# Mixture-of-experts block on one core: the down bias as gates times bias rows, added once to the output sums

### What is the reference?

```python
def moe_ffn(h, p):
    logits = (xt @ p['w_router'] + p['b_router']).astype(F32)
    top_val, top_idx = lax.top_k(logits, TOP_K)
    gates = jax.nn.softmax(top_val, axis=-1).astype(h.dtype)
    ...
    def expert_block(args):
        e, x_b = args
        gu = x_b @ w_gu[e] + b_gu[e]
        gate = jnp.minimum(gu[..., ::2], SWIGLU_LIMIT)
        up = jnp.clip(gu[..., 1::2], -SWIGLU_LIMIT, SWIGLU_LIMIT)
        return ((up + 1.0) * (gate * jax.nn.sigmoid(SWIGLU_ALPHA * gate))) @ w_dn[e] + b_dn[e]
    ...
    y = jnp.zeros((T + 1, D), yb.dtype).at[slot_tok].add(yb * slot_g[:, None])[:T]
```

### What was edited?

The bias of the down product leaves the passes. Each output sum starts as gates times bias rows: two products of 32 by 128 gates with 32 by 512 bias rows for each of the two token tiles, in f32, which VectorE copies into `YT`. `B3`, `BR` and `T3` are made for gate-up alone, and two pieces of the arena (`BD`) take the down rows by two transfers of their own. `SELD` goes, with its selection in each pass. The down product begins with its first weight product in place of a bias product, and the first expert is added like all others.

```diff
+        BD = [area(a, 512)[0][0:EXPERTS, :] for a in (512, 1536)]
...
             pool.wait_ge(st_ready, 18)
-            pool.dma_start(BR[0:96, :], moe_bias).then_inc(bias_in, 16)
+            pool.dma_start(BR[0:96, 0:2 * D], moe_bias[:, 0:2 * D]).then_inc(bias_in, 16)
+            pool.wait_ge(block_used, OUT_AT + OUT_BLOCKS)
+            for half in range(2):
+                at = 2 * D + half * 512
+                pool.dma_start(BD[half], moe_bias[0:EXPERTS, at:at + 512]).then_inc(bias_in, 16)
...
                 def combine(E, i, wide, n):
                     kept = PTES[(i - 1) % 2]
                     pe.wait_ge(yb_ready, E + i)
-                    if n == 0 and not (isinstance(E, int) and E + i < 2):
-                        pe.wait_ge(comb_read, E * 2 + (2 * i - 2))
+                    if n == 0:
+                        if isinstance(E, int) and E + i < 2:
+                            pe.wait_ge(base_step, 4)
+                        else:
+                            pe.wait_ge(comb_read, E * 2 + (2 * i - 2))
...
                     mm(ps[0:96, 4, 5 * TURNS:6 * TURNS], C("pick"), TO[:, :], start=True, stop=True).then_inc(pe_step, 1)
+                    base(0)
+
+                def base(n):
+                    if n:
+                        pe.wait_ge(base_step, 2)
+                    else:
+                        pe.wait_ge(bias_in, 48)
+                    for half in range(2):
+                        last = mm(ps[:, 6 + half, :], TT[0:EXPERTS, 2 + n, :], BD[half], start=True, stop=True)
+                    last.then_inc(base_step, 1)
...
-                        for half in range(2):
+                        for half in range(2 if chooser is not None else 0):
                             c = column + half * 512
                             mm(put(half), chooser[0:96, 0:P if wide else CAP], B3[0:96, c:c + 512], start=True, stop=False)
...
-                                          start=False, stop=(kq == 1 and k == 3))
+                                          start=(chooser is None and kq == 0 and k == 0), stop=(kq == 1 and k == 3))
...
                     gather(E, i + 1, ahead)
+                    if first:
+                        base(1)
...
-                    pe.wait_ge(seld_ready, E + (i + 1))
-                    products(4 if wide else 5, hidden, SELD, 2048, 8, None, turned)
+                    products(4 if wide else 5, hidden, None, None, 8, None, turned)
...
-                A(T3[0:96, :], BR[0:96, :], ACT.Copy).then_inc(bias_cut, 1)
+                A(T3[0:96, 0:2 * D], BR[0:96, 0:2 * D], ACT.Copy).then_inc(bias_cut, 1)
...
-                v.tensor_tensor(BR[0:96, :], BR[0:96, :], T3[0:96, :], ALU.subtract).then_inc(bias_cut, 1)
+                v.tensor_tensor(BR[0:96, 0:2 * D], BR[0:96, 0:2 * D], T3[0:96, 0:2 * D], ALU.subtract).then_inc(bias_cut, 1)
...
+                def base(n):
+                    dve.wait_ge(base_step, 2 * n + 1)
+                    v.tensor_copy(YT[:, n, :], ps[:, 6:8, :].rearrange("p b n -> p (b n)")).then_inc(base_step, 1)
...
-                    used = E * EXPERT_BLOCKS + (MOE_AT + i * EXPERT_BLOCKS)
                     n = 512 if wide else 256
-                    dve.wait_ge(block_used, used)
-                    select(SELD, C("pick")[0:96, 0:1] if first else PICK[0:96, column(E, i)], seld_ready)
...
                             onehot([SLOT[:, m, column(E, i + 1)] for m in range(2)], E, i + 1, ahead)
+                            if first:
+                                base(0)
+                    if first:
+                        base(1)
```

More of the change, by code:

```diff
@@ L365, in bass_two_blocks @@
         TU, SGM = xf[:, 0:512], xf[:, 512:1024]
-        SELG, SELD = xf[:, 1024:1088].bitcast(BF16), xf[:, 1088:1152].bitcast(BF16)
+        SELG = xf[:, 1024:1088].bitcast(BF16)
+        BD = [area(a, 512)[0][0:EXPERTS, :] for a in (512, 1536)]
         XS = xf[:, 1152:1664]
@@ L427, in bass_two_blocks @@
         xs_ready, xs_turned = sem("xs_ready"), sem("xs_turned")
-        selg_ready, seld_ready, clipped, sigm_ready, glu_done = (sem(n) for n in ("selg_ready", "seld_ready", "clipped", "sigm_ready", "glu_done"))
+        selg_ready, base_step, clipped, sigm_ready, glu_done = (sem(n) for n in ("selg_ready", "base_step", "clipped", "sigm_ready", "glu_done"))
         comb_done, comb_read, pt_turned, pte_ready = (sem(n) for n in ("comb_done", "comb_read", "pt_turned", "pte_ready"))
@@ L2305, in select, with add_expert @@
                     v.tensor_scalar(dst[0:96, :], C("ones")[0:96, :], chosen, None, ALU.mult).then_inc(done, 1)
-                def add_expert(E, i, n, added, start=False):
+                def base(n):
+                    dve.wait_ge(base_step, 2 * n + 1)
+                    v.tensor_copy(YT[:, n, :], ps[:, 6:8, :].rearrange("p b n -> p (b n)")).then_inc(base_step, 1)
+                def add_expert(E, i, n, added):
                     dve.wait_ge(comb_done, E * 2 + (2 * i - n))
@@ L2312, in add_expert @@
                     gate = GT[:, n, column(E, i - 1)]
-                    if start:
-                        v.tensor_scalar(y, src, gate, None, ALU.mult).then_inc(added, 1)
-                    else:
-                        v.scalar_tensor_tensor(out=y, in0=src, scalar=gate, in1=y, op0=ALU.mult, op1=ALU.add).then_inc(added, 1)
+                    v.scalar_tensor_tensor(out=y, in0=src, scalar=gate, in1=y, op0=ALU.mult, op1=ALU.add).then_inc(added, 1)
                 def turns_counted():
@@ L2373, in expert @@
                     first = isinstance(E, int) and E + i == 0
-                    start = isinstance(E, int) and E + i == 1
                     late = not (first or wide or extra)
-                    used = E * EXPERT_BLOCKS + (MOE_AT + i * EXPERT_BLOCKS)
                     n = 512 if wide else 256
-                    dve.wait_ge(block_used, used)
-                    select(SELD, C("pick")[0:96, 0:1] if first else PICK[0:96, column(E, i)], seld_ready)
                     for c in range(2):
@@ L2401, in expert @@
                             else:
-                                add_expert(E, i, 1, comb_read, start)
+                                add_expert(E, i, 1, comb_read)
                                 if not late:
-                                    add_expert(E, i, 0, comb_read, start)
+                                    add_expert(E, i, 0, comb_read)
                             dve.wait_ge(pt_turned, E + (i + 1))
                             onehot([SLOT[:, m, column(E, i + 1)] for m in range(2)], E, i + 1, ahead)
+                            if first:
+                                base(0)
+                    if first:
+                        base(1)
                     if late:
-                        add_expert(E, i, 0, comb_read, start)
+                        add_expert(E, i, 0, comb_read)
                     select(SELG, PICK[0:96, column(E, i + 1)], selg_ready)
```

8 lines of the change are left out of this document (4 added, 4 removed).

### What did one profiled run look like?

One profiled execution on the slowest core, in us unless ns is written; L12 is line 12 of the kernel. 1 busy time (PEld: TensorE's weight loads), 2 busy tenths in 40 slices (PEclk: granted clock), 3 DMA queues, 4 the chain that ended last, 5 costly groups with the idle time before them and its releaser, 6 DMA issues.

```text
span 2719.5 us, 41048 instructions
## 1 busy us (share of the span) xinstructions
PE 2630.4 (97%) x17415; PEld 1698.9 (62%) x17415; DVE 739.9 (27%) x1653; ACT 442.0 (16%) x852; POOL 11.5 (0%) x24
## 2 busy tenths in 40 slices
PE   9999999999999999999999998799998999989997
PEld 7777877777778877787778887433433334333432
DVE  1002610010006400035467665322222221212123
ACT  0001310010004200024332224111111110111111
POOL 0000000000000000000000000000000000000000
PEclk9999999999999999999999999799999999999999
DMA  8545154454445344462300104699999999999994
GB/s 290 180 154 199 66 203 153 153 195 148 153 154 200 130 151 153 154 242 99 117 25 4 49 4 172 253 420 420 420 419 415 420 420 414 392 415 420 420 391 187
DMA packets 91908, 637.41 MB, mean 234 GB/s; under 512 B 10664, under 2 KB 10664, under 8 KB 18304
## 3 DMA queue, kind: packets, MB, share of 16 engines
q1 hardware_dynamic: 90000, 628.62, 58.9%
q0 software_dynamic: 1744, 6.43, 1.0%
HBM read 632.38 MB, written 2.62 MB: 233 GB/s over the span
## 4 chain that ended last, share of the span: by engine, by line
PE 57%; issue 40%; DVE 2%; ACT 1%; DMA 0%; DVEq 0%; POOLq 0%; POOL 0%; SPq 0%
PE ps L657 22%; PE ps L668 11%; PE ps L864 6%; PE ps L755 4%; PE ps L815 2%; PE ps L1113 1%; PE ps L1124 1%; PE ps L1129 1%; PE ps L727 1%; PE ps L635 1%; PE ps L900 1%; PE ps L911 1%; PE ps L1025 0%; PE ps L1061 0%; PE ps L737 0%
## 5 line engine op out<-in xcount | busy, mean ns | idle before, releaser
L657 PE MATMUL ps<-X,ring 128*128 128x256 f32 x2816 | 617.9, 380 | 7.2 <-DMA ring<-weights 6.6
L657 PEld LDWEIGHTS ps<-X,ring 128*128 128x128 f32 x2816 | 536.1, 191 | 96.4 <-issue 25.3
L1300 PE MATMUL ps<-arena 128*64 128x512 f32 (+1 forms) x1224 | 352.0, 602 | 10.0 <-issue 10.0
L1300 PE MATMUL ps<-ring,arena 128*64 128x512 f32 (+1 forms) x1248 | 335.3, 596 | 1.3 <-ACT arena L1756 1.3
L668 PE MATMUL ps<-ring,arena 128*128 128x512 f32 x704 | 308.6, 592 | 0.0
L1838 DVE TENSOR_TENSOR arena<-ps,arena 128x512 f32<-128x512 f32 x44 | 30.4, 692 | 820.4 <-PE ps L657 813.0
L1300 PEld LDWEIGHTS ps<-arena 128*64 128x64 f32 (+1 forms) x1224 | 123.6, 145 | 178.5 <-issue 173.8
L668 PEld LDWEIGHTS ps<-ring,arena 128*128 128x128 f32 x704 | 133.8, 190 | 151.3 <-issue 149.2
L1300 PEld LDWEIGHTS ps<-ring,arena 128*64 128x64 f32 (+1 forms) x1248 | 110.0, 140 | 178.8 <-issue 175.2
L864 PE MATMUL ps<-arena,ring 128*128 128x256 f32 x784 | 173.0, 380 | 0.0
L864 PEld LDWEIGHTS ps<-arena,ring 128*128 128x128 f32 x784 | 147.7, 190 | 25.0 <-issue 5.6
(11 more groups left out here) (477 smaller groups left out, 2472.7 us busy)
## 6 DMA issues: line engine op xcount, KB each, us to landing
ring<-weights SPq DMA_DIRECT2D x366, 1024.0 KB, 6.9
arena<-weights SPq DMA_DIRECT2D x153, 1024.0 KB, 16.6
con<-weights SPq DMA_DIRECT2D x25, 1024.0 KB, 16.2
vec<-weights SPq DMA_DIRECT2D x25, 1024.0 KB, 15.6
vec<-weights SPq DMA_DIRECT2D x25, 512.0 KB, 13.8
con<-weights SPq DMA_DIRECT2D x25, 512.0 KB, 15.6
con<-consts SPq DMA_DIRECT2D x1, 1872.5 KB, 13.8
vec<-vectors SPq DMA_DIRECT2D x1, 1671.5 KB, 16.8
```

The source lines that it names most:

```text
L657: last = mm(dst[:, f, :], w[:, k, f * P:(f + 1) * P], X[:, k, :], start=(k == 0), stop=(k == KD - 1))
L1300: last = mm(put(half), stationary(4 * kq + k), part[:, at:at + 512], start=False, stop=(kq == 1 and k == 3))
```

### What were the times without the change?

| | us |
|---|---|
| median of 3 executions | 2717.43 (2715.28 to 2719.22) |
| profiled execution, its time | 2721.32 |
| its span | 2719.5 |
| TensorE busy | 2630.4 |
| VectorE busy | 739.9 |
| ScalarE busy | 442.0 |
| mean rate of the DMA engines | 234 GB/s |

### Faster or slower?

Run time stayed within half a per cent, up by 0.18%.

| | before | after |
|---|---|---|
| median of 14 executions, us | 2719.09 (2715.28 to 2724.39) | 2724.44 (2719.95 to 2728.60) |
| profiled execution, its time | 2721.32 | 2722.38 |
| its span | 2719.5 | 2720.6 |
| TensorE busy | 2630.4 | 2620.8 |

The ratio is 1.0018 with an interval of 1.0011 to 1.0025, that is 3.0 to 6.8 us slower. The ratio itself lies just inside 0.2%, its interval reaches beyond. A second set of executions gave 1.0015 (1.0006 to 1.0024). The forecast was 2720.7 us, 3.3 us above the 2717.43 of three executions of before; the median of 14 is 1.7 us higher than that, so of the 3.7 us between the forecast and the measured time 1.7 belong to the kernel before and 2.0 to the difference.

What follows compares the result with a forecast made beforehand. TensorE was taken to bound the kernel, with transfers following. Removed bias products 0, base products +2.7 and the turn +0.6 summed to +3.3 us on 2717.43, forecasting 2720.7 us, range 2712 to 2726.

Steps and rivals of the forecast that it cites:

- Removed bias products: Down-bias products in 32 passes: removal worth nothing, hidden behind ScalarE's copy of the transposes, with about 0.05 us of room.
- Base products: Four new f32 products in pass 0: 1.72 us per base, the second partly hidden by 0.70 us; +2.7 us together.
- The turn: Loop turn, twice: second stop comes after the loop's first instruction, bias pair done behind both stops; +0.6 us.
- The bias products did cost: Rival, in the passes: removing the down-bias products saves 7.7 us, giving 2713.0 us; chance 0.08.
- The turn costs more clock: Rival, at the loop's turns: merged idle time keeps 1.2 GHz longer, 2.4 us twice, giving 2725.5 us; chance 0.17.
- The second stop goes: Rival, at the loop's turns: loop starts behind the second stop's place, saving 9.9 to 14.3 us, giving 2708; chance 0.13.

Runs made afterwards that it cites:

- Experiment 5: The kernel before with the two down-bias products of every pass left out and 16 waits keeping the loop in place; 2719.99 us, ratio 1.0001.
- experiment 4: The changed kernel without the four base products, sums started at zero, 28 waits keeping the loop in place; 2721.45 us, ratio 1.0004 to the kernel before.
- experiment 6: The kernel before with the two down-bias products of every pass issued twice; 2721.30 us, ratio 1.0002.
- experiment 1: The kernel before with nine satisfied wait instructions ahead of the loop, so it starts where the changed kernel's does; 2720.37 us, ratio 0.9998.
- experiment 7: The changed kernel with the second half of the base products read from rows 32 to 63; 2722.58 us, ratio 1.0011 to the kernel before.
- experiment 2: The kernel before with ten satisfied wait instructions ahead of the loop; 2713.72 us, ratio 0.9978.
- experiment 3: The changed kernel with one more satisfied wait instruction ahead of the loop; 2716.56 us, ratio 0.9985 to the kernel before.

### Why was the prediction right, step by step?

**Removed bias products: 0, held.** Experiment 5 is the direct proof, and experiment 4 agrees. The cover named was ScalarE's copy, and the waits name it 32 times after the change, at the same distance from the copy as before. The second half of that step, that less than about 0.05 us of room would be left, was right in kind; experiment 6 shows that a pair more costs 0.01 to 0.08 us a pass and not the 0.17 that the room would give.

**Base products: +2.7, measured +3.2.** The mechanism held and the size was off. To see it, the clock must be alike. From the first bias product of the experts to the first copy of the hidden values, in before, in experiment 1 (before, with the loop moved), in after:

```profile
1735.68:1757.28 21.60, 21.07 (x101) 8.25 (x102) 7.14 (x33) 3.58 (x6) 0.00 (x0) 0.92 0.71 285
```
```profile
1737.42:1757.41 19.99, 19.45 (x101) 7.80 (x102) 7.76 (x37) 3.58 (x6) 0.00 (x0) 1.00 0.76 306
```
```profile
1735.43:1758.63 23.20, 23.20 (x109) 9.13 (x110) 9.31 (x37) 3.58 (x6) 0.00 (x0) 1.00 0.77 305
```

The profiled execution of before spent the beginning of this stretch at 1.2 GHz (0.92 in the mean), the other two ran at 2.4 GHz throughout. The clock's fall lies ahead of the experts and ends a few us earlier or later in each execution, so 1.6 us of the 3.2 hide in that comparison, and two spans may differ by less than the change costs. At equal clock it is 23.20 - 19.99 = 3.21 us. The sum has 1.72 + 1.02. In place of the first came 1.92: from L1277 to L1300 experiment 1 needs 0.29 us (1750.52 to 1750.81), after needs 2.21 (1748.52 to 1750.73). In place of the second came 1.31: from gather to transposes 2.42 us (1754.30 to 1756.72) against 3.73 (1754.21 to 1757.94). I had taken four equal steps of 0.43 us. The records stand at 1748.82, 1749.35, 1749.78, 1750.21 and the next product at 1750.73: the first and the last step, where the form of product changes, are 0.53 and 0.52. The same extra steps of 0.1 us stand in before at each combine of a narrow pass (from the last L1238 at 2330.24 to L1258 at 2330.77 and its next record at 2331.30, 0.53 us each where 0.43 is the rule; the step from that combine to the transposes is 0.43), and I could have read them there.

**A term that I left out: -0.3 to -0.8 us.** In lap 1 TensorE of before waited for a transfer once, in pass 7 (the 0.3 us in the earlier trace rows). After starts its first lap's work 3.2 us later against transfers that run at full rate, and that wait is gone. The stretch of this pass from L1321 to L1234 in before, and from L1339 to L1239 in after:

```profile
1934.49:1942.50 8.01, 8.01 (x38) 2.71 (x36) 2.44 (x5) 0.74 (x2) 0.00 (x0) 1.00 1.01 422
```
```profile
1935.84:1943.53 7.69, 7.69 (x39) 3.24 (x37) 2.44 (x5) 0.73 (x2) 0.00 (x0) 1.00 1.01 422
```

Pass 7 takes 29.43 us from copy to copy in before and 29.82 in experiment 1, 29.10 and 28.99 in the two profiles of after. The other profiles bear it out: the six without base products each have one such wait of 0.3 to 0.6 us and a pass 7 of 29.43 to 29.82 us, the five with them have none (0.2 us in experiment 7) and 28.99 to 29.10. Work added ahead of a wait for a transfer is paid back in part.

**The turn: +0.6, measured 0.** The second stop came after one instruction, as counted; the bias pair was done behind both. But the stretches from copy to copy kept their lengths (by 0.02 and 0.01 us), and over all profiles one long stop and two short ones can't be told apart (experiment 1). The low clock behind the first stop lasted 4.32 us and not 4.82, which may make up for part of it; as it varies from one execution to the next, 0 is known to about 1 us. The value lay inside the bounds given, -1.4 to +2.6.

**The rivals.** "The bias products did cost" fell with experiment 5. "The turn costs more clock" fell with experiment 1. "The second stop goes" did not happen, yet its mechanism is real and exact to the instruction (experiments 1 to 3, and the packets of the instruction queue). Its size was put at 4.95 to 7.2 us a turn and is 8 there, of which 4.7 come back as waits for transfers in each of the two laps that follow; 6.4 us are left of 16.4. I had put the resources in the right order and not asked how far behind the second one was.

Together: 0 + 3.2 - 0.3 (to 0.8) + 0 = 2.4 to 2.9 us, against 3.3 forecast and 3.0 to 6.8 in the first interval, 1.6 to 6.5 in the second. The base term was 0.5 us too low, the two others together about 1 us too high, and the errors nearly cancelled. That is luck in the number; the mechanism, removal at nothing and the new products at their full length, is what the experiments bear out.

### What carries over to other kernels?

A product that stands between transposes and a product that reads their copy costs nothing if it is done before the copy is (here 0.22 us of products beside a copy of 0.60), so taking 64 of them out buys nothing, while four products put where almost nothing covers them cost 3.2 us. Price an instruction by what TensorE waits for just behind it, and look for steps of 0.53 us in place of 0.43 where the form of product changes.

When a profile shows idle time by "issue" at a loop's turn, count the instructions from the loop's start to where the second stop comes, and try a few harmless ones ahead of it: here that was worth 8 us at a turn and 6.4 us in the time, more than the change itself could have been, and it can be lost again by any edit that moves the loop. Then ask what the next resource has left, and ask it at the place where its lead is smallest: the mean over a lap left 6.8 us, the lap gave 3.8.

### What did the runs show of the hardware that I had not expected?

- The place of the loop's first instruction is worth 8 us a turn, and the whole of it turns on a single instruction: nine more made no difference (0.9998), ten gave 0.9978. The branch itself takes 6.2 and 6.5 us with nine and 6.0 with ten; with ten only some 2 us of it show on TensorE, which still has work to run off.
- A stop of 7.6 us costs no more, to about 1 us, than one of 2.1 and one of 4.8 with a little work between; one of 1.9 us left the clock at 1.00 at both turns of experiment 2. In experiment 3 the clock fell at the second turn all the same, and from copy to copy that turn took 31.07 us against 29.08 at the first.
- Two products over 32 rows take 1.91 us in the same rows and 1.06 in different ones.
- Instructions come over a DMA queue of their own that the page lists: 124 packets or 122 tell the two starts of the loop apart without a look at the time.
- Fewer instructions can make a pass longer: 26.90 in place of 26.86 us, with the bias products ahead of the weight product gone (experiment 5). Why is open: the changed kernel has them gone too and keeps 26.86.
